# One trunk layer on eight cores: column halves of TensorE by column instead of by tile, and the bias transfers on GpSimd's queue

## What was changed

`own_rows` now puts the same 64 rows on both halves of TensorE's columns, with the first half of the output columns as the moving operand of the lower half and the second half as that of the upper. Every bank then holds finished sums, on 128 partitions and half as many columns. Query rows, mix, y, z and the gate and up rows take that layout. The sums over a whole row, for the norms, now lie in two partitions, and a matmul with `fold` adds them. Gate and up run in five chunks of 512 features and one of 256, tile by tile (`TURNED_TILES` is the order of the tiles). The residual y goes into the bank of the down projection by a matmul with the identity (`add_y`). The first halves of output tiles 0 and 1 are placed between the turns of pairs 6 and 7. GpSimd issues the 14 bias transfers, and the final store is four transfers from two engines.

```diff
-GU = 2 * P
-CHUNKS = D_FF // GU
-CHUNK_PIECES = 4
+GU = SEQ
+CHUNKS = -(-D_FF // GU)
+HALF = SEQ // 2
...
+TURNED_TILES = [j + NK // 2 * high for j in range(NK // 2) for high in range(2)]
...
     values(5)
     turn(6)
+    out(0, 0)
+    out(1, 0)
     turn(7)
+    norm_mix(GROUP_A)
     values(6)
     values(7)
...
+    out(0, 1)
     turn_mix(GROUP_A)
-    for n in range(6):
-        out(n)
-        use("out", n, 0)
+    out(1, 1)
+    norm_mix(GROUP_B)
+    out(2, 0, 1)
+    out(3, 0)
     turn_mix(GROUP_B)
+    out(3, 1)
+    out(4, 0, 1)
+    out(5, 0, 1)
     for half in range(2):
         for n in (6, 7):
-            step("out", n, half)
...
+            out(n, half)
+        step("keep_y", half)
     step("turn_y", 0)
-    step("add_low", 1)
-    step("keep_y", 0)
-    step("add_high", 1)
+    step("add_y", 0)
...
-            sp.wait_ge(squares_added, 1)
-            sp.wait_ge(rows_stored, 16)
-            for n in range(1, PAIRS):
...
+                elif e[0] == "spread_rstd":
+                    pool.wait_ge(squares_added, 1)
+                    pool.wait_ge(rows_stored, 16)
+                    for n in range(1, PAIRS):
+                        for side in range(2):
+                            load_bias(n, side)
...
-            def own_rows(bank, k, rows, w, count):
-                half = slice(k % 2 * OWN, (k % 2 + 1) * OWN)
-                return pe.matmul(bank[half, :], rows, w, start=k < 2, stop=k >= count - 2)
+            def own_rows(bank, rows, low, high, start, stop):
+                pe.matmul(bank[side_rows(0), :], rows, low, start=start, stop=stop)
+                return pe.matmul(bank[side_rows(1), :], rows, high, start=start, stop=stop)
...
+                elif e[0] == "norm_mix":
+                    pe.matmul(bank_of(e)[:, 0:1], fold, g_squares[:, g:g + 1], start=True, stop=True).then_inc(g_folded, 1)
...
+                elif e[0] == "add_y":
+                    half = e[1]
+                    pe.wait_ge(y_kept, half + 1)
+                    pe.matmul(y_bank(half), ident, y[:, half_cols(half)], start=True, stop=False)
...
-                    mm = own_rows(ps[:, SCORE + half, :], n, mix_turned[:, n, :], raw_piece(p)[:, half * SEQ:(half + 1) * SEQ],
-                                  PAIRS)
+                    mm = own_rows(y_bank(half), mix_turned[:, n, :], w[:, cols], w[:, SEQ + cols.start:SEQ + cols.stop], n == 0,
+                                  n == PAIRS - 1)
...
-                    dve.tensor_tensor(z[:, cols], ps[0:OWN, SCORE + half, :], y[:, cols], ALU.add).then_inc(z_low_added, 1)
...
-                    dve.tensor_tensor(z[:, cols], z[:, cols], z_low[half], ALU.add).then_inc(z_ready, 1)
...
+                elif e[0] == "square_z":
+                    act.activation(unread_z[half], y_bank(half), ACT.Square,
+                                   accum_out=z_squares[:, half:half + 1]).then_inc(z_squared, 1)
```

More of the change, by code:

```diff
@@ L102, in pieces @@
     order += [("out", n, 0) for n in range(PAIRS)]
-    order += [("gu", c, part) for c in range(CHUNKS) for part in range(CHUNK_PIECES)]
+    order += [("gu", c, part) for c in range(CHUNKS) for part in TURNED_TILES]
     order += [("down", f, 0) for f in range(FC)]
@@ L227, in turn_q, with norm_mix, out @@
         step("drain_turned_q", g)
+    def norm_mix(g):
+        job("norm_mix", g)
     def turn_mix(g):
+        step("scale_mix", g)
         job("turn_mix", g)
         step("drain_mix", g)
-    def out(n):
-        for half in range(2):
+    def out(n, *halves):
+        for half in halves:
             step("out", n, half)
-        spend("out", n, 0)
+            if half == 1:
+                spend("out", n, 0)
+                use("out", n, 0)
     for p, half, tiles in ((0, 0, (0,)), (1, 0, (1, 2)), (0, 1, (3,)), (1, 1, (4, 5, 6, 7))):
@@ L359, in plan @@
             spend("gu", c, part)
-            if (c, part) == (0, 0):
+            use("gu", c, part)
+            if (c, i) == (0, 1):
                 step("turn_y", 1)
[L362 to L367, removed]
+                step("add_y", 1)
+                step("square_y")
+            elif (c, i) == (0, 4):
+                step("norm_y")
+            if c >= 1 and i == 1:
+                step("turn_gu", c - 1)
+                step("gate", c - 1)
+        step("drain_gu", c)
+        if c == 2:
             step("load_gain")
-        if c >= 1:
-            step("turn_gu", c - 1)
-            step("gate", c - 1)
     for f in range(FC - 4):
@@ L384, in plan @@
                 spend("down", f, 0)
-    for what in ("low_rows", "sum_rows"):
-        for half in range(2):
-            step(what, half)
+        step("square_z", half)
     step("finish")
@@ L510, in hybrid_layer @@
         decay = mix[0:HEADS_D, 0:SEQ]
[L512 to L516, removed]
+        gain_rows = keys[:, 0, :]
+        z = keys[:, 1, :]
+        x_rows = keys[:, 2, :]
+        z_gained = x_rows
+        y = keys[:, 3, :]
         bias_flat = flat(bias, P, 6 * SEQ)
@@ L720, in wait_landed, with store @@
             eng.wait_ge(slot_landed[SLOT_OF[p][0]], 16 * LANDED_AT[p])
+        def store(eng, half):
+            cols = half_cols(half)
+            for side in range(2):
+                eng.dma_start(out[:, side * SEQ + cols.start:side * SEQ + cols.stop], z[side_rows(side), cols])\
+                    .then_inc(out_stored, 16)
         def first_half(half):
@@ L785, in _, with load_bias @@
                 load(p)
-            sp.wait_ge(squares_added, 1)
-            sp.wait_ge(rows_stored, 16)
-            for n in range(1, PAIRS):
[L789 to L796, removed]
             for p in range(11, len(PIECES)):
                 load(p)
[L799 to L803, removed]
+            sp.wait_ge(z_scaled[1], 1)
+            store(sp, 1)
+            sp.wait_ge(out_stored, 64)
         @block.gpsimd
         def _(pool):
+            def load_bias(n, side):
+                g, w = group_of(n), width_of(n)
+                if g == GROUP_D:
+                    src = bass.AP(tensor=band_add.tensor, offset=MASK_ROW * ROW, ap=[[1, OWN], [1, w]])
+                else:
+                    src = bass.AP(tensor=bias_rows, offset=(BIAS_ROW[g] + head_of(n, side)) * ROW + SEQ - w, ap=[[1, OWN], [1, w]])
+                pool.dma_start(bias_of(n)[side_rows(side), :], src).then_inc(bias_landed[n], 16)
             pool.memset(q_turned[:], 0.0).then_inc(zeros_ready, 1)
@@ new lines, in _ @@
+                    dve.tensor_tensor(hidden[:, f:f + blocks, :], gate_bank(c)[:, :, 1, :], silu[:, 0:blocks, :],
+                                      ALU.mult).then_inc(hidden_ready, 1)
+                elif e[0] == "square_z" and e[1] == 0:
+                    cols = half_cols(0)
+                    dve.wait_ge(gain_landed, 32)
+                    dve.wait_ge(z_squared, 1)
+                    dve.tensor_tensor(z_gained[:, cols], y_bank(0), gain_rows[:, cols], ALU.mult).then_inc(z_gain_ready, 1)
+                elif e[0] == "finish":
+                    cols = half_cols(1)
+                    dve.wait_ge(z_folded, 1)
+                    dve.tensor_scalar(z_mean[:], ps[:, VALUE, 1:2], 1.0 / D_MODEL, EPS, ALU.mult, ALU.add).then_inc(z_mean_ready, 1)
@@ L1250, in _ @@
                     pe.wait_ge(q_rows_ready, g + 1)
-                    for a in range(2):
-                        mm = pe.matmul(bank_of(e)[:, a * OWN:(a + 1) * OWN], q_rows[:, a * P:(a + 1) * P],
-                                       constant("sum_halves_back"), start=True, stop=True)
-                    mm.then_inc(turns_done, 1)
+                    pe.matmul(bank_of(e)[:, 0:P], q_rows[:], flip, start=True, stop=True).then_inc(turns_done, 1)
                 elif e[0] == "turn_vc":
@@ L1307, in _ @@
                             half = slice(side * OWN, (side + 1) * OWN)
[L1308 removed]
+                            mm = pe.matmul(value_bank(n)[half, :], probs_turned[:, n % 2, t * P + half.start:t * P + half.stop],
                                            v[:, half], start=t == 0, stop=t == tiles - 1)
                     mm.then_inc(values_ready, 1)
+                elif e[0] == "norm_mix":
+                    g = e[1]
+                    wait_bank(pe, e)
+                    pe.wait_ge(g_squared, g + 1)
+                    pe.matmul(bank_of(e)[:, 0:1], fold, g_squares[:, g:g + 1], start=True, stop=True).then_inc(g_folded, 1)
                 elif e[0] == "turn_mix":
@@ L1315, in _ @@
                     for a in range(2):
-                        n = 2 * g + a
-                        mm = pe.matmul(bank_of(e)[:, a * OWN:(a + 1) * OWN], mix[:, n * P:(n + 1) * P],
-                                       constant("sum_halves_back", OWN), start=True, stop=True)
+                        for side in range(2):
+                            half, n = side_rows(side), 2 * g + a
+                            mm = pe.matmul(bank_of(e)[half, a * OWN:(a + 1) * OWN], mix[half, n * HEAD_DIM:(n + 1) * HEAD_DIM],
```

(35 more changed lines are left out.)

307 lines of the change are left out of this document (139 added, 168 removed).

## The computation

```python
def reference(x, ...):                       # x: 1 x 512 x 1024, float32
    h = rmsnorm(x, norm1_g)
    qa, ka, va, qb, kb, vb, qc, kc, vc, qd, kd, vd, fd = split(h @ w_in)
    o_a = dilated_mixture(qa, ka, va, table_a)        # 4 heads of 64, T5 bias
    o_b = moba_attn(qb, kb, vb, table_b)              # 4 heads, T5 bias
    o_c = banded_attn(qc, kc, vc, 127, bias_c, sinks) # 4 heads, 2 key heads, T5 bias
    o_d = forgetting_attn(qd, kd, vd, log_sigmoid(fd + f_bias))
    mix = concat(o_a, o_b, o_c, o_d)                  # 512 x 1024
    x = x + group_rmsnorm(mix, mix_norm_g) @ w_out    # 1024 x 1024
    h = rmsnorm(x, norm2_g)
    x = x + (silu(h @ w_gate) * (h @ w_up)) @ w_down  # d_ff = 2816
    return rmsnorm(x, final_g)
```

## Where the time went without the edit

| what | us |
|---|---|
| median of 3 runs | 212.04 (211.48 to 239.95) |
| profiled execution, its own time | 211.12 |
| profiled execution, span of the slowest core | 209.3 |
| spans of the 8 cores | 205.2 to 209.3 |
| TensorE matmuls busy | 192.4 (92%) |
| VectorE / ScalarE / GpSimd busy | 62.1 / 74.4 / 18.9 |
| mean DMA rate, 16 DMA engines | 266 GB/s |

### Its profile

How to read it: one execution, slowest core, us unless ns; L and a number is a source line. 1 busy time by engine, 2 the same in 40 slices (tenths; PEclk the granted TensorE clock), 3 DMA queues, 4 the chain that set the end, 5 groups by cost and what they waited for, 6 DMA issues and landing times.

```text
span 209.3 us, 3016 instructions; the slowest of 8 cores (205.2 to 209.3 us)
## 1 busy us (share of the span) xinstructions
PE 192.4 (92%) x1136; PEld 118.2 (56%) x1136; DVE 62.1 (30%) x123; ACT 74.4 (36%) x151; POOL 18.9 (9%) x28
## 2 busy tenths in 40 slices
PE   6699999999999999999999689789999999999950
PEld 2278769798767997878788453333333333334310
DVE  1285311569642004014231110332213113100061
ACT  3386731663243543003456540334132122100041
POOL 3002001990000010000010110010000000000001
PEclk9999999999999999999999966999999999999995
DMA  4999899899999995879999799999999999992002
GB/s 93 237 336 269 231 326 249 190 280 315 317 361 328 323 339 169 266 260 291 273 313 279 216 347 291 305 352 321 345 343 304 370 326 277 327 323 99 0 0 50
DMA packets 17293, 55.70 MB, mean 266 GB/s; under 512 B 2248, under 2 KB 2504, under 8 KB 17280
## 3 DMA queue, kind: packets, MB, share of 16 engines
q1 hardware_dynamic: 17120, 54.99, 84.4%
q10 hardware_dynamic: 160, 0.52, 1.0%
HBM read 55.22 MB, written 0.29 MB: 265 GB/s over the span
## 4 chain that ended last, share of the span: by engine, by line
PE 72%; DMA 8%; DVE 5%; SPq 5%; ACT 4%; issue 3%; POOL 1%; POOLq 0%; DVEq 0%; ACTq 0%
PE ps L1163 36%; PE ps L1155 9%; DMA raw<-in_weights 8%; PE ps L1157 8%; PE ps L1156 8%; PE ps L1283 3%; SPq L760 2%; PE ps L1357 2%; DVE w_lo L728 2%; PE ps L1308 1%; PE ps L1317 1%; PE ps L1295 1%; PE ps L1286 1%; SPq L757 1%; ACT w_hi L855 1%
## 5 line engine op out<-in xcount | busy, mean ns | idle before, releaser
L1163 PE MATMUL ps<-raw,h 128*64 128x512 f32 (+1 forms) x164 | 31.0, 514 | 0.6 <-issue 0.6
L1155 PE MATMUL ps<-w_hi,h 128*128 128x256 f32 (+1 forms) x96 | 28.2, 294 | 0.0
L1156 PE MATMUL ps<-w_lo,h 128*128 128x256 f32 (+1 forms) x96 | 27.0, 282 | 0.0
L1157 PE MATMUL ps<-w_hi,h 128*128 128x256 f32 (+1 forms) x96 | 27.0, 281 | 0.0
L1155 PE MATMUL ps<-h,w_hi 128*128 128x512 f32 (+1 forms) x64 | 24.1, 376 | 2.5 <-DVE h L1005 1.6
L1157 PE MATMUL ps<-h,w_lo 128*128 128x512 f32 (+1 forms) x64 | 23.4, 366 | 0.0
L1156 PE MATMUL ps<-h,w_hi 128*128 128x512 f32 (+1 forms) x64 | 23.4, 365 | 0.0
L728 DVE TENSOR_TENSOR w_lo<-raw,w_hi 128x1024 fp32r<-128x1024 f32 (+1 forms) x12 | 15.0, 1264 | 16.7 <-ACT w_hi L855 16.7
L1155 PEld LDWEIGHTS ps<-w_hi,h 128*128 128x128 f32 x96 | 18.1, 189 | 2.2 <-issue 2.0
L1163 PEld LDWEIGHTS ps<-raw,h 128*64 128x64 f32 x164 | 11.0, 136 | 14.7 <-issue 12.1
L967 ACT ACTIVATE probs<-ps,rstd_y 64x512 f32<-64x512 f32 x11 | 7.5, 685 | 30.7 <-PE ps L1163 30.7
(11 more groups left out here) (131 smaller groups left out, 224.0 us busy)
## 6 DMA issues: line engine op xcount, KB each, us to landing
raw<-in_weights SPq DMA_DIRECT2D x58, 512.0 KB, 13.0
tile_slots<-in_weights SPq DMA_DIRECT2D x16, 512.0 KB, 13.3
split_slots<-in_weights SPq DMA_DIRECT2D x15, 512.0 KB, 10.5
raw<-in_x_turned SPq DMA_DIRECT2D x8, 256.0 KB, 8.3
raw<-in_weights SPq DMA_DIRECT2D x2, 520.0 KB, 10.1
raw<-in_weights SPq DMA_DIRECT2D x4, 256.0 KB, 7.4
bias<-bias_rows SPq DMA_DIRECT2D x8, 128.0 KB, 3.4
vals<-in_weights SPq DMA_DIRECT2D x2, 512.0 KB, 11.4
```

Source lines behind the costliest of these rows:

```text
L1155: pe.matmul(bank, a[0], b[0], start=first, stop=False)
L1156: pe.matmul(bank, a[0], b[1], start=False, stop=False)
L1157: return pe.matmul(bank, a[1], b[0], start=False, stop=last)
L1163: return pe.matmul(bank[half, :], rows, w, start=k < 2, stop=k >= count - 2)
```

## Timing with the edit

The edit saved 2.8% of the run time.

The changed kernel took 206.87 us (median; 205.55 to 211.47), the kernel before 212.22 us beside it. The ratio is 0.9716 with a 95% interval of 0.9649 to 0.9783, so it is faster by 2.8%. The ratio leaves out executions in which the cores of one die ran at a lower clock, two of the four of the changed kernel, so it rests there on 205.55 and 206.35 us, while the medians in microseconds include them. In the profiled executions the spans of the eight cores went from 205.2 to 209.3 us down to 199.8 to 203.8 us; the medians over the cores are 207.75 and 202.05 us.

What follows compares the result with a forecast made beforehand. TensorE was taken to set the time where the change acts, with transfers a second limit. Gains of 9.6 us less 2.2 us of costs gave about 7 us, so 205 us, range 200.5 to 210.

Steps and rivals of the forecast that it cites:

- The end of attention: First seam, from 116.75 us through the output matmuls: filling perhaps 2.5 us and a clock that stays up 2.6 us.
- filling by output tiles and group norms: Output tiles and group norms put between the last turns and values at the end of attention: perhaps 2.5 us.
- 2.6 us of clock: In the output matmuls, granted clock 0.81 before: a clock that stays up gives back 24 x 0.11 = 2.6 us.
- 1.5 us for y: Second seam: two additions become one of half the columns, gate and up start on the first scaled tile: 1.5 us.
- Turned rows and the residual: Eleven turns become five of four 128-wide blocks and a shorter one, about 1.5 us won; two identity matmuls cost 0.9 us.
- Narrower matmuls: Two narrower matmuls cost 0.48 us where one of 512 in the down projection costs 0.46; 60 replaced: 1 to 1.5 us lost.
- The transfers leave room for the sum: Transfer engines, 0.99 busy after 122 us, are a second limit but end ahead of TensorE, leaving room for the gain.
- The tail: Behind the last matmul, 7.6 us: it loses an addition and halves the columns of the others, 1.5 us won.
- GpSimd's queue: GpSimd's 14 issues delay masked biases, group A's keys wait, TensorE stalls and its clock falls: 5 us lost there, 213 us.

## Afterwards

### Why the prediction was right, and which of its steps were wrong

The forecast was 205 us with a range of 200.5 to 210, from a sum of about 7 us. The changed kernel took 206.87 us against 212.22, 5.35 us less and 2.8% by the ratio. The direction and the range held. Two steps were wrong, with opposite signs, and a further cost was not foreseen. So the total came near in part because these misses partly cancel: 1.7 us won where 1 to 1.5 were to be lost, and 3.0 and 1.8 us lost where nothing was.

**The main cause** is the column layout, which puts every product on 128 partitions and half as many columns. Most of the gain lies between the attention's last head groups and the first gate and up matmul, and there the median core went from 51.6 us to 45.8, counted from the turned mix of group D. The kernel before has a hole in this stretch in which TensorE waits for ScalarE, GpSimd and VectorE, and behind the hole it runs at half clock. The parts of these 5.8 us come apart by two runs. On cores whose clock stays up, the stretch took 49.9 us in the old layout and 46.7 us in the changed kernel with its early output tiles put back behind the last values: 3.3 us are the layout's, with its shorter operations and the group norms where the change puts them. The early tiles won 0.9 us more in the new layout, 45.8 us, but only 0.1 us in the old one. The last 1.6 us are the clock, which cost the median core that much before and nothing after. The time of the whole kernel says the same: the old layout with the early tiles took 210.25 us against 211.93 (1.0% less), and the new layout without them 206.69 us (2.3% less).

**The end of attention: right in its sum, by other shares.** The forecast had 2.5 us of filling by output tiles and group norms, 2.6 us of clock and 1.5 us for y, 6.6 in all; 5.8 us were measured. At full clock, from the last scores to the first output matmul the old layout took 6.3 us and the new one without early tiles 4.6, so 1.7 us of the 2.5 came from shorter operations and earlier norms, and 0.9 from the early tiles. The clock gave 1.6 us at the median core, and 3.4 on the core that the forecast had read. From the first output matmul to gate and up the new layout without early tiles won 0.9 us, which is 1.3 without the one identity matmul of 0.43 us in it; that is y's 1.5. The last 0.7 us were won in the scores and values ahead of the hole and had not been forecast. The reason given for the clock, that early tiles keep it up, was too narrow: without them the changed kernel kept it up on seven cores of eight.

**Turned rows and the residual: right as a net.** Forecast were 1.5 us won and 0.9 us lost to the two identity matmuls, 0.6 net; gate and up took 0.7 us less, with one of the two identity matmuls in it and the other ahead of it.

**Narrower matmuls cost 1 to 1.5 us: wrong.** They cost next to nothing. The query projection, with twice as many matmuls of half the width, took 7.8 us in place of 7.7. The down stage, again with twice as many of half the width, took 19.7 us once the transfers did not hold it up, and 19.6 us in the old layout once every matmul had a partner. The forecast had compared an average over a stage of 256-column matmuls, 0.24 us, with one of 512, 0.46 us, and missed that the 0.46 itself holds a loss. In the old layout a tile uses one column half only, and tiles on opposite halves run at once. The down projection ran 3 tiles, then the last turned rows, then 19 tiles. Both numbers are odd, so each run ended with two matmuls that had the other half idle beside them. With runs of 4 and 18 tiles in the old layout the down stage fell from 21.3 to 19.6 us, and the kernel took 209.58 us against 211.11 (ratio 0.9933). In the new layout every tile uses both halves, whatever their number. This is the layout's own gain of 1.7 us, where a loss was forecast. The Trainium skill, page "TensorEngine Tiling (Array Packing)", section "Key Properties", says that different tiles can execute weight loads and matmuls in parallel; by that rule a pair on two column halves takes the time of one. The trace agrees: 36 paired matmuls took 15.65 us, 0.87 us a pair, and a matmul on the upper half started 0.02 us after one on the lower half that stands two places ahead of it in the program.

**The transfers leave room for the sum: wrong.** They did not. TensorE's work was now done so early that it overtook the last weights. It waited for the last three down tiles, 2.6 us in three waits on core 2, and then ran at half clock there. On every core it waited for one to three of the last tiles; the clock fell on two. With 2.4 MB less to load in the last six tiles the median core's down stage fell from 22.7 to 19.7 us; the same cut in the kernel before changed nothing (21.35 against 21.34 us, ratio 0.998). So 3.0 us of the gain were given back here. The time of the kernel fell by less, to 205.24 us. In the profiled execution two cores set it that came 3 us late to the middle of the kernel, each after a longer wait of TensorE for turned queries and 1.7 us of low clock behind it. The forecast looked at the share of the transfer engines, 0.99, and at their end ahead of TensorE's, and did not reckon the distance. On core 2 the down stage begins at 173.3 us after the change; with 19.7 us for its matmuls it would end at 193.0 us, and the wait for the last weights ended at 193.8 us. Before, the transfers of this core ended by 194 us and its matmuls at 201.6 us. The end of the transfers had itself moved: from 190 to 195 us their engines were busy for 0.38 of the time against 0.15 before, which makes it about 1 us later, as an estimate from these shares. The Trainium skill, page "DMA: Bandwidth & Descriptors", section "Specifications", gives a limit of about 358 GB/s from HBM for one core. The trace has 323 GB/s on core 2 from 122 to 140 us with the transfer engines fully busy, which is below it, but single stretches of 5 us reach 400 GB/s (core 7 of the changed kernel with the cut transfers, 120 to 125 us), so it is no bound for short stretches here.

**A cost of 1.8 us that was not forecast.** The turned mix of group D comes at 84.56 us in place of 82.80. TensorE waits there for 1.1 us on every core, by the chain of waits of the changed kernel, core 2:

```profile
82.99 0.25 PE ps L1166
...
83.26 0.07 DVE keys L1038
83.33 0.54 issue
83.87 0.29 DVE mix L1106
...
84.29 0.45 PE ps L1329 x8
```

VectorE comes to the scaling of the mix only after it has drained the keys of the projection before, because the event list now has the scaling there, next to the turn that needs it; in the kernel before it had scaled this mix at 75.9 us on core 2. About 0.7 us more are lost ahead of that, where TensorE waits for the turned queries of group D (0.5 to 1.4 us by core, against 0 to 0.8 before). Putting the bias transfers back on SyncE left both losses in place, so they are not those of the queue. Moving the scaling was not tried.

**The tail: right.** Forecast were 1.5 us, and 2.0 were won: from the last down matmul to the end the median core needs 5.7 us in place of 7.7.

**GpSimd's queue: neither the gain nor the danger.** The strongest way to the other side was that its transfers delay the masked biases, that the keys of group A then wait, and that TensorE stalls. The first two came to pass and the third did not. VectorE waited 3.5 us for the last masked bias ahead of those keys on core 2, but the changed kernel with the bias transfers on SyncE took 206.07 us against 206.87, with overlapping intervals of the ratio, and its stages began at the same times to within 0.03 us at the median until the down stage.

### What to carry to other kernels

A gain made in a stage that TensorE bounds reaches the end only as far as the transfers are ahead of it: measure the distance in time between the last landing and the matmul that needs it, not the share alone. Where two column halves of TensorE run at once, count the work on each half between two interruptions: in this kernel an odd number of tiles left one half idle for two matmuls, while the order of the matmuls within a run made no difference that a trace shows. A hole in TensorE's work costs its own length and then more, by the clock behind it, and halving the idle time was enough here on seven cores of eight. Moving work into a hole can win by the clock alone: the early tiles in the old layout won 1.7 us at the median core and only 0.1 us on cores at full clock. Compare such a stretch on cores with the same clock before putting a gain down to the work that was moved.

### What the runs showed of the hardware that was not expected

The clock's price came in steps. In the stretch from 111 to 141 us each core lost 0, 1.7, 3.4 or 5.1 us to it, whole multiples of 1.7, and cores that ran the same program with the same hole differed: before, seven of eight lost time, and with either part of the change one of eight, in one profiled execution each. The rest of the stretch was alike to 0.03 us on cores at full clock.

The bias transfers landed much later when GpSimd issued them, as the list of transfers shows (KB each, median us to landing), first with SyncE issuing them in the changed kernel, then with GpSimd:

```profile
bias<-bias_rows SPq DMA_DIRECT2D x8, 128.0 KB, 4.6
...
bias<-in_band_add SPq DMA_DIRECT2D x2, 128.0 KB, 3.7
```

```profile
bias<-bias_rows POOLq DMA_DIRECT2D x8, 128.0 KB, 14.2
...
bias<-in_band_add POOLq DMA_DIRECT2D x2, 128.0 KB, 8.8
```

That is two to three times as long. VectorE waited 3.5 us for the last masked bias ahead of the keys of group A, which it did not do with SyncE as the issuer; but TensorE's stages began at the same times in both. The two cases differ in more than the queue. SyncE waits for the stored bias rows before it issues them, and no weights are issued meanwhile: from 30 to 40 us the transfer engines were 0.91 and 0.87 busy on core 2 and 0.57 and 0.65 on core 4, against 0.92 and 1.06, and 0.93 and 1.03, with GpSimd as the issuer. So a queue of its own was no fast lane here while weight transfers kept the same engines full; which part of the 14 us is waiting beside them was not measured.
